# Writing the first seven expert jobs out in a line in front of the job loop

**Profiler page.** The page is one execution under the profiler, slowest core; times in us unless marked ns, Lnnn a source line. Parts: engine busy times, 40 slices in busy tenths (PEclk is TensorE's granted clock), DMA queues, the critical chain, the costliest instruction groups (busy, mean ns, idle before and its releaser), DMA issues.

```text
span 2786.3 us, 71820 instructions
## 1 busy us (share of the span) xinstructions
PE 2522.9 (91%) x33094; PEld 1689.5 (61%) x33094; DVE 866.0 (31%) x1865; ACT 758.5 (27%) x1461; POOL 387.6 (14%) x349
## 2 busy tenths in 40 slices
PE   5987899899899989898688888899999999999998
PEld 3765888666577767676477788453534344443534
DVE  3375566522422231157455544200000100000000
ACT  3335455412322222243455533100100000000000
POOL 1320455200000004341244400000000000000000
PEclk8998999999999999999899999899999999999999
DMA  6432000032244432321000032798989889898985
GB/s 283 155 132 99 4 4 4 26 115 97 78 167 166 181 132 104 141 84 46 17 4 4 4 145 92 306 369 326 382 318 374 339 353 358 332 357 333 380 322 218
DMA packets 41554, 512.26 MB, mean 184 GB/s; under 512 B 4768, under 2 KB 6048, under 8 KB 6304
## 3 DMA queue, kind: packets, MB, share of 16 engines
q1 hardware_dynamic: 39344, 492.88, 45.7%
q10 hardware_dynamic: 1440, 12.54, 1.1%
q0 software_dynamic: 464, 2.10, 0.2%
HBM read 503.31 MB, written 4.19 MB: 182 GB/s over the span
## 4 chain that ended last, share of the span: by engine, by line
PE 84%; DVE 8%; issue 3%; ACT 3%; DMA 1%; POOL 1%; DVEq 0%; ACTq 0%; POOLq 0%
PE psum L533 83%; ACT work L1116 2%; DMA co<-in_consts 1%; PE psum L1044 1%; DVE hbuf L1562 1%; DVE work L1717 1%; DVE rstd L1619 1%; PE psum L669 1%; DVE work L1785 1%; DVE small L1637 0%; DVE proj L1612 0%; POOL work L2034 0%; ACT L1116 0%; DVE work L1788 0%; DVE work L1704 0%
## 5 line engine op out<-in xcount | busy, mean ns | idle before, releaser
L533 PE MATMUL psum<-work 64*64 64x64 f32 (+5 forms) x13108 | 502.6, 238 | 97.1 <-DVE work L1785 19.7
L533 PEld LDWEIGHTS psum<-work 64*64 64x64 f32 (+4 forms) x13108 | 430.4, 139 | 159.2 <-issue 65.5
L533 PE MATMUL psum<-ring,work 128*32 128x512 f32 (+2 forms) x5568 | 469.0, 495 | 35.4 <-issue 35.4
L533 PE MATMUL psum<-moe_ring,work 128*32 128x256 f32 (+2 forms) x5952 | 432.7, 448 | 0.0
L1116 ACT ACTIVATE work<-psum 128x512 f32<-128x512 f32 (+2 forms) x564 | 228.2, 418 | 745.4 <-PE psum L533 728.3
L533 PEld LDWEIGHTS psum<-ring,work 128*32 128x32 f32 x5568 | 179.3, 112 | 307.0 <-issue 262.3
L533 PEld LDWEIGHTS psum<-moe_ring,work 128*32 128x32 f32 x5952 | 191.8, 110 | 230.1 <-issue 162.8
L533 PE MATMUL psum<-in_h,in_w 128*128 128x512 f32 (+1 forms) x960 | 213.7, 381 | 21.3 <-ACT in_h L1116 10.7
L533 PE MATMUL psum<-gu_h_hi,gu_w 128*128 128x512 f32 x704 | 220.8, 395 | 11.6 <-ACT gu_h_hi L1116 10.4
L533 PEld LDWEIGHTS psum<-in_h,in_w 128*128 128x128 f32 x960 | 170.5, 196 | 60.3 <-issue 14.3
L1957 DVE SCALAR_TENSOR_TENSOR work<-psum,modt,work 128x256 f32<-128x256 f32 x72 | 29.0, 475 | 488.5 <-PE psum L533 488.5
(11 more groups left out here) (200 smaller groups left out, 2842.0 us busy)
## 6 DMA issues: line engine op xcount, KB each, us to landing
ring<-in_w_exp SPq DMA_DIRECT2D x56, 2048.0 KB, 9.5
moe_ring<-in_w_exp SPq DMA_DIRECT2D x56, 1536.0 KB, 8.0
moe_ring<-in_w_exp SPq DMA_DIRECT2D x40, 2048.0 KB, 11.3
ring<-in_w_exp SPq DMA_DIRECT2D x40, 1536.0 KB, 7.5
ring<-in_w_mod SPq DMA_DIRECT2D x24, 2048.0 KB, 7.8
ring<-in_w_mrg SPq DMA_DIRECT2D x16, 1536.0 KB, 6.4
ring<-in_w_gu SPq DMA_DIRECT2D x11, 2048.0 KB, 7.8
ring<-in_w_in SPq DMA_DIRECT2D x10, 2048.0 KB, 7.8
```

Of the source, the lines that this page charges most:

```text
L533: return pe.matmul(o_, lhsT, rhs, start=start, stop=stop, **kw)
```

**Starting point.**

| what | before |
|---|---|
| time, median of three | 2785.73 us |
| profiled execution | 2788.12 us, span 2786.3 us |
| granted TensorE clock, mean | 0.96 |
| TensorE busy | 2522.9 us (91%) |
| VectorE, ScalarE busy | 866.0 us (31%), 758.5 us (27%) |
| instruction queue q8 | 273 packets, 4.47 MB |

**Computes.**

```python
def moe_swiglu(h, router, wg, wu, wd):
    logits = (h @ router).astype(jnp.float32)
    top_v, top_i = lax.top_k(logits, TOP_K)      # TOP_K = 2, 8 experts
    w = jax.nn.softmax(top_v, axis=-1).astype(h.dtype)
    out = jnp.zeros_like(h)
    for e in range(N_EXPERTS):
        we = jnp.sum(jnp.where(top_i == e, w, 0.0), axis=-1, keepdims=True)
        out = out + we * swiglu(h, wg[e], wu[e], wd[e])
    return out

def swiglu(h, wg, wu, wd):
    return (jax.nn.silu(h @ wg) * (h @ wu)) @ wd
```

**Modification.** The body of the loop becomes a function `job(j)` on TensorE, ScalarE and VectorE. It is called seven times with constants, and then from a loop whose number of turns is smaller by seven (with no extra jobs, one turn). That number is computed by two more VectorE instructions and is loaded into a register by each of the three engines. The DMA queue's loop over jobs 1 to 7 is written out as well. The work of a job, its order and its buffers stay.

```diff
+UNROLLED = NE - 1
@@ sync engine (DMA queue)
             def expert(e, j):
                 for m in range(NI):
-                    if isinstance(j, int) and m < NS:
+                    if isinstance(j, int) and j == 0 and m < NS:
                         slot_free(max(i for i in range(N_STATIC) if i % NS == m))
-                    elif isinstance(j, int) and m < NSM:
+                    elif isinstance(j, int) and j == 0 and m < NSM:
                         sp.wait_ge(pe_done.sem, pe_done.count("logits"))
                     else:
                         sp.wait_ge(X["used"], ended(j, m - NSM))
...
-            expert(0, 0)
-            with sp.Fori(1, NE) as j:
+            for j in range(NE):
                 expert(j, j)
@@ TensorE
                     jobs_here = pe.value_load(ctrl[0:1, NJ + 1:NJ + 2], min_val=NE, max_val=NJ)
+                    looped = pe.value_load(ctrl[0:1, NJ + 2:NJ + 3], min_val=NE - UNROLLED, max_val=NJ - UNROLLED)
...
-                    with pe.Fori(0, jobs_here) as j:
+                    def job(j):
...
+                    for j in range(UNROLLED):
+                        job(j)
+                    with pe.Fori(0, looped) as j2:
+                        job(j2 + UNROLLED)
                     scatter(jobs_here)
@@ ScalarE and VectorE: the same four edits
...
@@ VectorE, ahead of the jobs
-                dv(dve.tensor_copy(ctrl[0:1, NJ + 1:NJ + 2], rt[0:1, 150:151]), "ctrl")
+                dv(dve.tensor_copy(ctrl[0:1, NJ + 1:NJ + 2], rt[0:1, 150:151]))
+                dv(ts(rt[0:1, 151:152], place[0:1, 15:16], float(NE - UNROLLED), None, ALU.add))
+                dv(dve.tensor_copy(ctrl[0:1, NJ + 2:NJ + 3], rt[0:1, 151:152]), "ctrl")
```

More of the change, by code:

```diff
@@ L1467, in _ @@
                     jobs_here = act.value_load(ctrl[0:1, NJ + 1:NJ + 2], min_val=NE, max_val=NJ)
+                    looped = act.value_load(ctrl[0:1, NJ + 2:NJ + 3], min_val=NE - UNROLLED, max_val=NJ - UNROLLED)
                     def gathered(j):
@@ L1496, in _, with job @@
                     gathered(0)
-                    with act.Fori(0, jobs_here) as j:
+                    def job(j):
                         outputs(j)
@@ L1506, in _ @@
                         gathered(j + 1)
+                    for j in range(UNROLLED):
+                        job(j)
+                    with act.Fori(0, looped) as j2:
+                        job(j2 + UNROLLED)
                     outputs(jobs_here)
@@ L1937, in _ @@
                 dv(ts(rt[0:1, 150:151], place[0:1, 15:16], float(NE), None, ALU.add))
-                dv(dve.tensor_copy(ctrl[0:1, NJ + 1:NJ + 2], rt[0:1, 150:151]), "ctrl")
+                dv(dve.tensor_copy(ctrl[0:1, NJ + 1:NJ + 2], rt[0:1, 150:151]))
+                dv(ts(rt[0:1, 151:152], place[0:1, 15:16], float(NE - UNROLLED), None, ALU.add))
+                dv(dve.tensor_copy(ctrl[0:1, NJ + 2:NJ + 3], rt[0:1, 151:152]), "ctrl")
                 dv(dve.memset(m_GwT, 0.0), "gwt0")
                 jobs_here = dve.value_load(ctrl[0:1, NJ + 1:NJ + 2], min_val=NE, max_val=NJ)
+                looped = dve.value_load(ctrl[0:1, NJ + 2:NJ + 3], min_val=NE - UNROLLED, max_val=NJ - UNROLLED)
                 def one_hot(j):
@@ L1971, in _, with job @@
                 one_hot(0)
-                with dve.Fori(0, jobs_here) as j:
+                def job(j):
                     scattered(j)
@@ L1977, in _ @@
                     hidden(j, 1, 15)
+                for j in range(UNROLLED):
+                    job(j)
+                with dve.Fori(0, looped) as j2:
+                    job(j2 + UNROLLED)
                 scattered(jobs_here)
```

**Outcome.** Faster: a run takes 1.8% less time than it did.

The changed kernel takes 2736.45 us, the median of four runs (2731.58 to 2738.43), against 2784.45 us before (four runs, 2783.1 to 2787.99). The ratio is 0.9823, with a 95% interval from 0.9806 to 0.984: faster by 1.8%, or 48 us.

A forecast was written before the change was run, and what follows sets the result against it. TensorE was taken to set the expert stage's time, with loop turns on its path. 2785.7 - 51.8 (seven turns) + 1 (added work) = 2735 us, or 2742 us if entering the loop costs a turn; given 2736 us, range 2730 to 2746 us.

The forecast's parts named there:

- The price of a turn: Between TensorE's jobs: 5.0 us of issue plus 2.4 us of slow matmuls, 7.4 us of some 126.6 us.
- slow start: First 96 matmuls after a turn of TensorE's loop: 12.73 us instead of 10.3 us, costing 2.4 us.
- Only TensorE's turns count: Other engines' loops: their turns lie in time that they wait for TensorE anyway.
- Seven turns, not six: TensorE's stream: six turns save 44.4 us; with a cheap passage into the loop, seven save 51.8 us.
- the passage from the line into the loop: From the seventh written-out job into the loop: taken as cheap; at a full turn's cost the time would be 2742 us.
- leaving the loop: End of TensorE's last job, 2773.74, to the scatter, 2774.69: nearly free, the wait being ScalarE's copies.
- The weights keep up: Weight DMA in the jobs: 44.1 MB in 119.2 us needs 370 GB/s, below 429 GB/s, so it should still hold.
- The other side: Written-out jobs: code fetch beside weights stalls TensorE some 8 us in each of seven, ending near 2790 us; slower 0.03.
- What was allowed against it: Ahead of the jobs: two small VectorE instructions and one more register load, an estimated 1 us.

**Why the prediction was right.**

The main cause, stated outright: in the kernel before, each jump back to the start of TensorE's 126.5 us loop body made the engine wait for code that it had to fetch again. While it waited, 5.1 us, no matmul ran, and for the first matmuls afterwards its granted clock was low (0.81 behind one turn, over 12.2 us). The written-out stream fetches its code too, 12 packets of 16 KB in 119 us, but without a wait. Writing the jobs out took these seven turns from the stream, and the time from one job to the next fell from 126.54 to 119.05 us, 7 x 7.49 = 52.4 us in all.

- **The price of a turn.** The forecast took 5.0 us of gap and 2.4 us of slow start. The seven gaps sum to 35.4 us, 5.06 us each, and 7.49 - 5.06 = 2.43 us are the slow start. A written-out kernel with a pause of 4.8 us and no jump between jobs had such a slow start too: 12.20 us for the first 96 matmuls behind the second pause and 12.73 us behind the fifth (12.73 us behind a turn), and 7.06 us more a job. So the clock's share comes with the idle time, not with the jump.
- **Only TensorE's turns count.** With TensorE alone written out, the kernel took 0.9834 of the time before (0.9817 to 0.985), the full change 0.9823 (0.9806 to 0.984). With everything but TensorE written out it took 0.9997 (0.9988 to 1.0007).
- **Seven turns, not six.** The forecast took the passage from the line into the loop to be cheap, by likeness to leaving the loop. No row showed it then, but it holds: the seventh period is 119.05 us like the others (2518.92 to 2637.97 us), with no gap.
- **The weights keep up.** Forecast were 370 GB/s, measured 371, at a DMA share of 0.93 (0.89 over the 121 us of a job before), and TensorE waits for none of them.
- **The other side did not come.** The price against the change was to be a stall of some 8 us in each written-out job, because its code is fetched while the weights fill the DMA engines. No row stood behind the 8 us, they are the size that would eat the gain. The straight stream moves 12 code packets in 119 us beside 371 GB/s of traffic, and TensorE is busy for all 119 us.
- **What was allowed against it.** About 1 us was allowed for the work ahead of the jobs. From ScalarE's last copy of the turned tokens (1746.94 before, 1745.96 after) to the first gather matmul (1760.96 in both) it is 14.0 us before and 15.0 us after, the 1 us of the forecast. One term was missing: the first job starts slower. Its first piece of 372 matmuls takes 42.86 us and not 41.76 us, 1.1 us more, with a granted clock of 0.65 over its first 10 us and not 0.77. It goes with the work ahead of the jobs and not with the straight code. The same piece took 42.83 us where TensorE kept its loop and the rest was written out, and 42.72 us where only TensorE was written out. All these kernels compute how many turns are left for the loop, and TensorE stands still for 13.1 us ahead of the first job and not for 12.1 us. Whether that 1 us alone sets the clock back later was not tested.

The sum with measured terms is 52.4 - 1.0 - 1.1 = 50.3 us. The two profiled spans differ by 51.3 us, of which 1.0 us is that the kernel reached the stage earlier in that execution. The medians differ by 48 us, and the runs after spread over 7 us.

That 2736 us came within 0.5 us of 2736.45 is partly luck. The sum gave 2735 us, and 1 us was added without a reason. The turns gave 52.4 us and not 51.8, the slower first job of 1.1 us was left out, and the kernel before measured 2784.45 us over four runs and not 2785.73. The forecast gain was 49.7 us, the measured one 48.0.

**Why a turn took 5 us.** The forecast said only that the turn costs it. The runs split it. With no expert weights being loaded, a turn of the same loop took 2.5 us, so the other half comes from the weights on their way: in the gap the share of the DMA engines was 1.0, at 429 GB/s. The last code packet ahead of the first matmul started 2.0 to 2.4 us into the gap beside the weights, and between 0.4 us ahead of the gap and 0.1 us into it without them. It took about 1 us either way, and the first matmul followed 1.6 to 1.8 us behind its end in all fourteen gaps. That this packet holds the code waited for is read from this order in time. With the loop body cut to half as well, the turns cost nothing, and 104 of 273 code packets disappeared: no code packet moves in the window of a whole job, so the shorter body must have stayed in the engine. So the price is not that of the branch or of the loop's registers, which that run still has.

The Trainium skill, in "Runtime: NRT & Kernel Launch", section "Instruction fetch mechanics", says that "A taken branch whose target isn't in the current 2-page window forces a DMA fetch of the target page before execution can continue", and gives TensorE 128 KiB of instruction memory, refilled in 16 KiB blocks. The traces agree with the stall. On the size they agree too: a job's 14 packets of 16 KB are 229 KB, more than that memory, and were fetched on every turn, while half of them, an estimated 115 KB, were not. On the window of two pages they do not: the shorter body is some seven blocks long, and the jump back to its start neither fetched nor stalled. Here the measurement decides. The size at which this turns was not searched for.

**What to carry to other kernels.**

Look for "issue" ahead of the first matmul of each loop turn, and for a slow piece behind it: here 5.1 us and 2.4 us in every 126.5 us, invisible in a busy share of 91%. In this kernel only the loop of the engine that sets the end was worth writing out, and with half the body (and no weights on the way) its turn was already free. Before doing so, check that what feeds the engine can follow the shorter period (370 GB/s needed, 429 seen).

**What was not expected of the hardware.**

- The fetch at a jump suffers from the kernel's own DMA traffic: 5.1 us a turn beside the weights, 2.5 us without them. The packet takes about 1 us either way, but starts some 2.5 us later.
- A backward jump over half of this body, 62 us of matmuls, cost no time that the chain of waits shows, seven times out of seven.
- Without the weights the granted clock fell in four of the seven turns, with gaps of 2.58 to 2.62 us, and not in three, with gaps of 2.20 to 2.50 us. The 336 matmuls behind the gap took 35.6 to 35.7 us in the four, and 34.05 us in the three. In the windows behind the gaps of 2.50, 2.61 and 2.20 us (the last two columns are DMA share and GB/s, PEclk stands before them):

```profile
1893.20:1905.00 11.80, 11.76 (x120) 4.40 (x124) 0.00 (x0) 0.00 (x0) 0.00 (x0) 1.00 0.01 3
...
2015.10:2027.00 11.90, 11.89 (x96) 3.50 (x96) 0.00 (x0) 0.00 (x0) 0.00 (x0) 0.86 0.01 3
...
2261.64:2272.00 10.36, 10.36 (x96) 3.13 (x96) 0.00 (x0) 0.04 (x1) 0.00 (x0) 1.00 0.01 3
```
